# Tile 0's second block: 2.7 steps per expert row, with its residual additions and last turning four steps later

**Profile.** One profiled execution on the slowest core, in us unless ns is written; L12 is line 12 of the kernel. 1 busy time (PEld: TensorE's weight loads), 2 busy tenths in 40 slices (PEclk: granted clock), 3 DMA queues, 4 the chain that ended last, 5 costly groups with the idle time before them and its releaser, 6 DMA issues.

```text
span 1147.4 us, 14102 instructions
## 1 busy us (share of the span) xinstructions
PE 933.9 (81%) x4718; PEld 408.6 (36%) x4718; DVE 733.0 (64%) x2001; ACT 516.4 (45%) x1395; POOL 295.4 (26%) x298
## 2 busy tenths in 40 slices
PE   4998977866767769855899958897868799999998
PEld 4664532211222223221233422222333234554564
DVE  5876786789999676448656665755667742342354
ACT  5332246533433644324556654555575632322232
POOL 0000233443334334334332223332224510000000
PEclk9999997878778888977799978999997799999999
DMA  7043889999999999999999998999999987637630
GB/s 303 31 184 129 344 308 420 420 422 420 404 357 378 423 422 391 428 422 420 399 428 425 426 423 329 423 420 422 426 422 357 420 323 295 239 140 294 234 147 19
DMA packets 51881, 391.17 MB, mean 341 GB/s; under 512 B 5808, under 2 KB 10544, under 8 KB 11616
## 3 DMA queue, kind: packets, MB, share of 16 engines
q0 software_dynamic: 37536, 270.91, 57.6%
q1 hardware_dynamic: 13696, 118.63, 25.8%
q10 hardware_dynamic: 576, 0.72, 0.2%
HBM read 389.19 MB, written 1.05 MB: 340 GB/s over the span
## 4 chain that ended last, share of the span: by engine, by line
PE 46%; DVE 22%; DMA 18%; ACT 11%; issue 3%; SPq 0%; POOL 0%; DVEq 0%; ACTq 0%
DMA expert_rows<-in_peer_uv,peer_idx 16%; PE bank L1839 16%; PE bank L1499 10%; DVE expert_rows L1444 8%; PE bank L1197 4%; ACT L1569 2%; PE bank L2112 2%; DMA x_res<-in_x 2%; DVE r L1011 2%; ACT L1480 1%; PE bank L2071 1%; PE bank L1710 1%; PE bank L1746 1%; PE bank L1111 1%; PE bank L453 1%
## 5 line engine op out<-in xcount | busy, mean ns | idle before, releaser
L1499 PE MATMUL bank<-expert_rows,peer_diag 64*64 64x512 f32 x2048 | 323.0, 718 | 129.3 <-ACT peer_diag L1485 128.3
L1515 POOL DMA_INDIRECT expert_rows<-in_peer_uv,peer_idx x256 | 282.2, 1102 | 532.2 <-PE bank L1499 486.2
L1444 DVE CUSTOM_DVE_ANT_0 expert_rows<-expert_rows,HN 128x1024 f32<-128x1024 f32 x256 | 309.7, 1222 | 102.3 <-DMA expert_rows<-in_peer_uv,peer_idx 101.0
L1839 PE MATMUL bank<-w_ring,b_xt 128*128 128x512 f32 (+1 forms) x576 | 274.7, 604 | 3.3 <-DVE b_xt L1640 3.3
L1480 ACT ACTIVATE peer_dots<-peer_dots 128x1 f32<-128x1 f32 x256 | 51.5, 201 | 323.5 <-DVE peer_dots L1444 323.1
L1499 PEld LDWEIGHTS bank<-expert_rows,peer_diag 64*64 64x64 f32 x2048 | 62.3, 149 | 302.5 <-ACT peer_diag L1485 237.5
L1839 PEld LDWEIGHTS bank<-w_ring,b_xt 128*128 128x128 f32 x576 | 100.0, 192 | 134.9 <-issue 127.4
L1485 ACT ACTIVATE peer_diag<-peer_eyes,peer_dots 128x64 f32<-128x64 f32 x256 | 89.0, 348 | 11.9 <-PE bank L1499 3.7
L1481 ACT ACTIVATE peer_dots<-peer_dots,peer_ex 128x1 f32<-128x1 f32 x256 | 75.4, 294 | 8.4
L1569 ACT ACT_TABLE_LOAD x51 | 65.4, 1283 | 21.2 <-DMA cols<-in_cols 5.7
L1197 PE MATMUL bank<-w_ring,xt 128*128 128x512 f32 (+1 forms) x160 | 60.5, 524 | 1.4 <-DMA w_ring<-in_w_query 1.3
(11 more groups left out here) (407 smaller groups left out, 1137.1 us busy)
## 6 DMA issues: line engine op xcount, KB each, us to landing
w_ring<-in_w_in_e SPq DMA_DIRECT2D x16, 2048.0 KB, 10.8
w_ring<-in_w_in_o SPq DMA_DIRECT2D x14, 2048.0 KB, 10.1
w_ring<-in_w_query SPq DMA_DIRECT2D x6, 2048.0 KB, 8.5
w_ring<-in_w_out_e SPq DMA_DIRECT2D x4, 2048.0 KB, 10.1
w_ring<-in_w_out_o SPq DMA_DIRECT2D x4, 2048.0 KB, 12.0
w_ring<-in_w_in SPq DMA_DIRECT2D x2, 2048.0 KB, 14.9
w_ring<-in_w_out SPq DMA_DIRECT2D x2, 2048.0 KB, 7.9
expert_rows<-in_peer_uv,peer_idx POOLq DMA_INDIRECT x256, 12.4
```

The lines of the kernel that those rows point to most:

```text
L1444: t.dve.tensor_tensor_reduce(u, u, t.HN[:, it // PH, :], 1.0, 0.0, ALU.mult, ALU.add, self.dots[:, it, k:k + 1]).then_inc(*self.dotted.add())
L1499: ins = t.pe.matmul(t.PS[2 * T + r][HALF * c:HALF * (c + 1), :], self.diag[tokens, n % self.RD, :], self.slot(n)[tokens, D + c * 512:D + ( ...
L1515: t.pool.indirect_dma_start(self.slot(n), None, t.dram["peer_uv"], bass.IndirectOffsetOnAxis(ap=self.idx[:, it, k:k + 1], axis=0)).then_in ...
L1839: ins = t.pe.matmul(pa[:, 0:n], L.xt[:, k, :], t.w.at(i, k, 0, n), start=k == 0, stop=k == KT - 1)
```

**Starting point.**

- median of 3 runs: 1149.2 us (1147.76 to 1151.55)
- profiled execution: 1149.35 us, span 1147.4 us
- TensorE (PE): 933.9 us busy, 81%
- VectorE (DVE): 733.0 us, 64%
- ScalarE (ACT): 516.4 us, 45%
- GpSimd (POOL): 295.4 us, 26%
- expert row gathers: 256, 270.91 MB on their queue
- DMA: 340 GB/s read over the span, 420 to 428 GB/s in the full slices

**Task.**

```python
def first_block(x, ...):          # attention + SSM mixer, then an expert layer
    h = h + mixed @ w_out
    h = h + peer_ffn(rms_norm(h, norm2_g), ...)
    return h[:, N_META:]

def peer_ffn(h, w_query, sub_keys, peer_u, peer_v):
    # 8 heads, 16 of 16384 single-neuron experts each, for every token
    u_sel = peer_u[idx]
    act = gelu(einsum('chkd,cd->chk', u_sel, hc)) * g
    v_sel = peer_v[idx]
    return einsum('chk,chkd->cd', act, v_sel)

def even_layer(x, ...):           # first layer of the second block
    h = rmsnorm(x, ln) @ w_in
    mixed = concatenate([oa * silu(az), ob * silu(bz)])   # two attentions, gated
    return x + mixed @ w_out

def odd_layer(x, ...):            # second layer: the same shape, other attentions
    return x + mixed @ w_out

def reference(x, ...):
    return second_block(first_block(x, ...), ...)
```

**Patch.** AHEAD goes from 2.35 to 2.7, so that each turn of the loop behind row 140 emits 2.7 steps of tile 0's second block. In exchange tile 0 gets empty steps (settle, 4): before the turning of the gated output in each of its two layers, and before each residual addition, which then stands four steps later on VectorE. Tile 1 has settle 0, and its order is as before. Every instruction is kept; only their order on the engines' queues differs.

```diff
-EVEN_PACE, ODD_PACE, AHEAD = (1.0, 0.8), (0.7, 0.45), 2.35
+EVEN_PACE, ODD_PACE, AHEAD = (1.0, 0.8), (0.7, 0.45), 2.7
@@ class Lane
-        self.each, self.lag, self.lead = 512 // w, 2, (3, 0)[T]
+        self.each, self.lag, self.lead, self.settle = 512 // w, 2, (3, 0)[T], (4, 0)[T]
@@ project, dve()
             if kind == "add":
+                for _ in range(L.settle):
+                    yield
                 x = t.X[:, T, c:c + n]
                 t.dve.wait_ge(*summed.at(j + 1))
                 t.dve.tensor_tensor(x, banks[j % nb][:, 0:n], x, ALU.add).then_inc(*shut.add())
```

**Effect.** Change in run time: +0.62%.

The changed kernel takes 1158.44 us (1156.8 to 1160.06, six runs), the kernel before 1151.44 us (1147.76 to 1153.13, six runs): a ratio of 1.0062, 95% interval 1.0042 to 1.0082. It is 7 us slower. The profiled execution has a span of 1156.9 us, 9.5 us above that of the kernel before (1147.4 us).

The account below looks back on a forecast made before the run. The prediction took the expert rows' transfers to set the pace, with an engine-work tail of about 10 us. Its terms, 6.5 + 0.7 + 3 - 3 - 2 = 5.2 us saved, gave 1144 us, range 1135 to 1153.

Parts of the forecast that it names:

- Transfers set the pace in the whole stretch: Beside tile 0's second block, row transfers at 2.5 us each set the pace; the last row lands near 927 us.
- The price set for closer packing: Attention steps packed closer were to cost 3 us, as the 2.6 us lost at 860 us.
- The way to a slower end: During attention, held row slots stop transfers for 15 us more, giving 1154 us; slower had a chance of 0.18.
- Tile 0 ends some nine rows early: At the last rows, the sums come near 931 us, 6.5 us earlier, and a 0.7 us addition behind them goes.
- The four-step delays: They take most of PE's 8.8 us b_mixed wait and VectorE's 17.9 us before additions; 3 us of transfers return.
- TensorE meets tile 1 at a lower clock: TensorE meets nine rows without a product beside them at a lower clock, costing 2 us.

**Why the prediction failed.**

The prediction was 1144 us, 5.2 us faster than 1149.2 us; the change made the kernel slower, 1158.4 us against 1151.4 us (ratio 1.0062, interval 1.0042 to 1.0082).

**The main cause.** Tile 0's odd layer has 50 steps of attention behind its projection. These steps take nearly the same time whether 18 or 22 expert rows stand beside them: 58.9 us with 22 rows in the kernel before, 57.1 us with 22 when only the empty steps were added, 57.8 us with 19 when only the pace was changed, 55.3 us with 18 in the changed kernel. A row alone costs 2.5 us of transfers, so 22 rows (55 us) fill this time and 18 (45 us) do not. At 2.7 steps per row the slots of the rows stay occupied, gathers wait, and the transfers run dry: 306 GB/s moved beside these steps, where 388 GB/s had, while ahead of them both kernels moved 413 to 414 GB/s. By the difference of 82 GB/s, 4.5 MB are missing after 55.3 us, about four rows. They arrive at the end instead, where a row costs 2.7 us, and the last dot product starts at 939.68 us, not 931.45 us; counted from the first row beside tile 0's second block it is 10.1 us later.

That it is this stretch was shown by changing it alone: with 2.0 steps per row there, and 2.7 and the empty steps everywhere else, the kernel took 1147.8 us (0.9969 of the kernel before, 0.9954 to 0.9983). With 2.0 for as many steps in the projection of the same layer, and the same end of tile 0, it stayed slower than before (1.0037, 1.0017 to 1.0056). Without the empty steps the same slower attention took the kernel from 1.0034 (1.0021 to 1.0048) to 0.9985 (0.9960 to 1.0009).

What holds the rows there is, by the traces, mostly a series of handovers, and no transfer. The chain that ended last runs through the 50 steps on engine work alone: about 23.3 us of TensorE, 19.6 us of VectorE and 15.2 us of ScalarE in the kernel before, 21.5, 18.0 and 15.3 us in the changed one. In either, ScalarE's part holds six table loads, 7.7 us, between the functions of the attention and the row's gelu. Part of it in the changed kernel (start us, us; L1569 and the 1.28 us on L1480 are table loads):

```profile
880.57 1.28 ACT L1569
881.86 1.24 ACT b_s L2200 x8
883.12 1.28 ACT L1480
...
885.34 1.28 ACT L1569
```

One row and one attention item take 4.8 us here, of which 2.56 us are two table loads, to the exponentials and back to the gelu. The Trainium skill (ScalarE activation tables: per-element evaluation and per-set limits, section What a function is on this engine) says that two functions in different sets are one table load of 1283 ns apart; the trace agrees, with 1.28 us.

The largest loss, from 840 to 850 us, stands behind TensorE, which first waits 4.2 us for VectorE's b_pT and then works without a break until 853.53 us (the chain, then two windows of 5 us, with granted clock, DMA share and GB/s last):

```profile
838.64 1.11 PE bank L2091 x4
839.77 1.94 PE bank L2116 x8
841.71 1.92 PE bank L1499 x8
843.63 1.04 PE bank L2260 x4
844.67 1.60 PE bank L2116 x8
846.27 3.62 PE bank L1499 x16
849.89 3.64 PE bank L2271 x64
```

```profile
840.00:845.00 5.00, 5.00 (x24) 3.27 (x24) 2.89 (x7) 1.69 (x6) 0.95 (x1) 0.50 0.38 157
845.00:850.00 5.00, 5.00 (x26) 2.06 (x28) 4.82 (x9) 0.56 (x3) 1.51 (x1) 0.52 0.61 211
```

At this clock eight matmuls of the rows (L1499) take 1.92 us; at a granted clock of 1.00, at 833.31 us, they took 1.09 us. GpSimd's timeline of the same kernel shows the consequence:

```profile
834.70 1.25 POOL L1515 DMA_INDIRECT expert_rows<-in_peer_uv,peer_idx  x1 [2.09 <-PE bank L1499]
843.93 0.95 POOL L1515 DMA_INDIRECT expert_rows<-in_peer_uv,peer_idx  x1 [7.97 <-PE bank L1499]
848.49 1.66 POOL L1515 DMA_INDIRECT expert_rows<-in_peer_uv,peer_idx  x1 [3.61 <-PE bank L1499]
```

Only three gathers start in 14 us, each after a wait for TensorE to spend an older row; at 2.5 us a row the transfers could have taken five or six. Over the 50 steps the mean granted clock was 0.66, where it was 0.77 before. How much of the 55 us the lower clock is was not separated from the handovers.

**Step by step.**

- *Transfers set the pace in the whole stretch, so the last row lands near 927 us whatever tile 0 does.* This is the step that failed. It held in the odd layer's projection, where 424 GB/s moved in both kernels. The Trainium skill (Perfetto Trace Analysis, section Roofline) gives about 435 GB/s for a core's 16 DMA engines; the full windows here, 421 to 428 GB/s, stay just below it. It did not hold in the odd attention, where the kernel before, at 388 GB/s, was already a little short of it. The last row came just before 939.68 us and not near 927 us. The price set for closer packing was 3 us; measured by the DMA share in windows of 5 us, the loss between 820 and 900 us rose from 3.3 to 11.7 us, by 8.4 us. The way to a slower end that the prediction named, transfers stopping for 15 us more and 1154 us, was this mechanism; it was given a chance of at most 0.18 and 1154 us, 4.4 us less than measured.
- *Tile 0 ends some nine rows early, so the last row needs only about 4 us.* Right: the sums started 4.3 us after the last dot product did, where it had been 6.0 us, and no addition follows them. Eight rows stood behind tile 0's last addition, at 926.38 us; VectorE had waited 6.39 us for TensorE before that addition, and then ran the first five dot products back to back.
- *The four-step delays take most of TensorE's 8.8 us wait before the early turning, and 3 us of transfers come back.* The wait is gone. From 680 to 700 us the DMA share rose from 0.75 to 0.86, 2.2 us, a little under the 3 us. But the waits of VectorE before the residual additions did not shrink: 19.9 us in four waits, after 17.9 us in three.
- *TensorE meets tile 1 at a lower clock, 2 us.* Right in kind: at a granted clock of 0.50 around 940 us the first 48 product instructions took 23.80 us instead of 20.87, 2.9 us.

**What stays open.** The pace alone gave 1.0034 (1.0021 to 1.0048) and the empty steps alone 1.0022 (1.0003 to 1.0040), the latter by a tail of tile 0 that the faster pace takes away. Whether the empty steps add time at the faster pace, from 1154.7 to 1158.4 us, is not shown, as the intervals of the two overlap; the traces show fewer transfers beside the attention with them (306 for 362 GB/s), but not why. Where the attention is slowed they cost nothing that can be seen: 0.9969 with them, 0.9985 (0.9960 to 1.0009) without. A load of 4 MB moved into the gap did not mend it (1.0056, 1.0034 to 1.0078): a gap opened ahead of it instead, from 820 to 840 us, where steps hold the rows as well.

TensorE's clock remains a rival for the mechanism. Its mean over the 50 steps was 0.77 in the kernel before, 0.81 with the empty steps alone and 0.82 with the slower attention, where 380 to 390 GB/s moved. It was 0.65 to 0.69 in the changed kernel, with the pace alone, with the slower projection and with the slower attention without empty steps, where 306 to 363 GB/s moved. No run changes the clock and leaves the steps as they are, so it is open whether it makes the rows late or follows from late rows.

**What to carry to other kernels.**

When work is interleaved with a stream of transfers, set the rate for each stretch, not for the whole: put many rows beside work whose time is set by handovers (here a row cost 1.3 us there, though 2.3 us in the kernel without the empty steps), and few beside work that already fills the transfers (2.2 us). A mean DMA share of 1.0 does not tell how close a stretch is to running dry; compare the time of its steps with rows x transfer time (here 58.9 us with 22 x 2.5 us), and ask what is left when the pace takes rows away. Ending one program early is worth only what its tail costs, and the rows left behind it come at their full price.

**What the runs showed of the hardware that was not expected.**

Slack in the transfers was taken up by rows only for a moment. With 4 MB of weights held back, the gathers moved 7.8 MB from 800 to 820 us (6.4 MB with the loads there), then 3.9 MB from 820 to 840 us (6.3 MB), and the dot products came as late as before (128.8 us for 33 rows, 129.3 us with the loads there). The gathers waited for slots and not for bandwidth: in that run the seven that started between 816 and 847 us each waited for TensorE to spend a row.

A busy share is not a rate: in the changed kernel the DMA share was 1.00 from 830 to 835 us at 424 GB/s, and 1.01 from 930 to 935 us at 324 GB/s.

TensorE was about as busy beside the odd attention before and after, 72% and 71% of the 50 steps, yet at a granted clock of 0.77 and 0.66.
